# Expert blocks of 32 rows in four column tiles, with the down product one block late

### What does this kernel compute?

```python
def hier_moe(h, ...):                      # h: (n, 1024)
    g_sel = argmax(h @ wr_g + br_g)        # one of 4 groups
    top_val, top_idx = top_k(e_in, 2)      # two of the 4 experts of that group
    combine = ...                          # (n, 16), two entries a row that aren't zero
    for e in range(16):
        hid = silu(h @ w_gate[e]) * (h @ w_up[e])     # 1024 -> 512
        y = y + (hid @ w_down[e]) * combine[:, e:e + 1]
```

### Which lines change?

The block has 32 rows, so the experts' rows are filled up to multiples of 32. The first half of a block (gate and up) goes into one PSUM bank in four column tiles of 32: gate columns 0 to 255, gate 256 to 511, up 0 to 255, up 256 to 511. The silu and the product are one instruction each on 64 partitions and 256 columns; the hidden rows are turned in two transposes. The down product is in four column tiles of 256 columns and is made one block late, behind the next block's first half; its result is stored one block lower in `hbuf`. The finished block is stored with one DMA, with 1 KB pieces, and the transfers of even and odd blocks count on two semaphores, so that those of two blocks are in flight. The number of blocks of a layer is made even.

```diff
-BLOCK = 64
+BLOCK = 32
-MAX_BLOCKS = 2 * N_TOK // BLOCK + N_EXP
+MAX_BLOCKS = 2 * N_TOK // BLOCK + 2 * N_EXP
...
 (TensorE)
-                            for half in range(2):
-                                cols = slice(256 * half, 256 * half + 256)
-                                for k in range(KD):
-                                    pe.matmul(gu[half][0:64, 0:256], hgt[:, k, :], wg[:, k, cols], start=(k == 0),
-                                              stop=(k == KD - 1), tile_position=(0, 0))
-                                    mm = pe.matmul(gu[half][64:128, 0:256], hgt[:, k, :], wu[:, k, cols],
-                                                   start=(k == 0), stop=(k == KD - 1), tile_position=(0, 64))
-                                mm.then_inc(gu_full[l], 1)
-                            turn_hidden(g, 0)
-                            turn_rows(g + 1)
-                            turn_hidden(g, 1)
...
+                def down(wd):
+                    for m in range(4):
+                        for j in range(4):
+                            mm = pe.matmul(yb[32 * j:32 * j + 32, 0:256], hidt[:, m % 2, BLOCK * (m // 2):BLOCK * (m // 2 + 1)],
+                                           wd[:, m, 256 * j:256 * j + 256], start=(m == 0), stop=(m == 3),
+                                           tile_position=(0, 32 * j))
+                    mm.then_inc(y_full[l], 1)
...
+                def first_half(g, v):
+                    wg, wu = [expert_weights(s, 8) for s in expert_slots(l, v)[:2]]
+                    pe.wait_ge(hgt_ready[l], g + 1)
+                    for k in range(KD):
+                        for j, w in enumerate((wg, wg, wu, wu)):
+                            mm = pe.matmul(gu[32 * j:32 * j + 32, 0:256], hgt[:, k, :],
+                                           w[:, k, 256 * (j % 2):256 * (j % 2) + 256], start=(k == 0),
+                                           stop=(k == KD - 1), tile_position=(0, 32 * j))
+                    mm.then_inc(gu_full[l], 1)
+                    turn_rows(g + 1)
...
+                    with pe.Fori(0, more) as i:
+                        first_half(first + i + 1, v)
+                        down_before(first + i + 1, v)
+                        turn_hidden(first + i + 1)
+                    if not last:
+                        weights_landed(four + (v + 1) // 4, (v + 1) % 4)
+                        first_half(end, (v + 1) % 4)
+                    down_before(end, v)
+                    if not last:
+                        turn_hidden(end)
...
 (ScalarE)
+                with act.Fori(0, n_pairs) as pair:
+                    for j in range(2):
+                        g = 2 * pair + j
+                        act.wait_ge(gu_full[l], g + 1)
+                        act.activation(sg[0:2 * BLOCK, :], bank[1][0:2 * BLOCK, 0:256], ACT.Silu).then_inc(sg_ready[l], 1)
+                        act.wait_ge(hgt_full[l], g + 2)
+                        act.copy(hgt[:, :, :], bank[0][:, 0:KD * BLOCK].rearrange("p (k r) -> p k r", k=KD)
+                                 ).then_inc(hgt_ready[l], 1)
-                    act.wait_ge(rows_moved[l], 48 * g + 48)
+                        act.wait_ge(rows_moved[j][l], 32 * pair + 16)
+                        act.sem_inc(rows_ok[l], 1)
+                        act.wait_ge(y_ready[l], g + 1)
-                    for h in range(2):
-                        act.dma_start(hbuf[bass.ds(g * BLOCK, BLOCK), 512 * h:512 * h + 512],
-                                      y_ring[BLOCK * h:BLOCK * h + BLOCK, bass.ds((g % Y_BUFS) * 512, 512)]
-                                      ).then_inc(rows_moved[l], 16)
-                    act.dma_start(hg_ring[0:BLOCK, bass.ds((g % HG_AHEAD) * D, D)],
-                                  hbuf[bass.ds((g + HG_AHEAD) * BLOCK, BLOCK), :]).then_inc(rows_moved[l], 16)
+                        act.dma_start(hbuf[bass.ds(g * BLOCK, BLOCK), :].rearrange("r (q n) -> q r n", q=4),
+                                      y_ring[:, bass.ds(((g + 3) % Y_BUFS) * 256, 256)]).then_inc(rows_moved[j][l], 16)
+                        act.dma_start(hg_ring[0:BLOCK, bass.ds((g % HG_AHEAD) * D, D)],
+                                      hbuf[bass.ds((g + 1 + HG_AHEAD) * BLOCK, BLOCK), :]).then_inc(rows_moved[j][l], 16)
...
 (VectorE, in the loop over the blocks)
+                    dve.wait_ge(sg_ready[l], g + 1)
+                    dve.tensor_tensor(hid[0:2 * BLOCK, :], sg[0:2 * BLOCK, :], bank[1][2 * BLOCK:4 * BLOCK, 0:256],
+                                      ALU.mult).then_inc(hid_ready[l], 1)
                     dve.wait_ge(y_full[l], g + 1)
                     dve.sem_inc(dve_steps, 1)
+                    dve.tensor_copy(y_ring[:, bass.ds(((g + 3) % Y_BUFS) * 256, 256)], bank[3][:, 0:256]
+                                    ).then_inc(y_ready[l], 1)
+                    dve.wait_ge(hidt_full[l], g + 1)
+                    dve.tensor_copy(hidt[:, :, :], bank[2][:, 0:4 * BLOCK].rearrange("p (k r) -> p k r", k=2)
+                                    ).then_inc(hidt_ready[l], 1)
+                    dve.wait_ge(hgt_full[l], g + 2)
+                    dve.wait_ge(rows_ok[l], g + 1)
+                    dve.sem_inc(dve_steps, 1)
+                    take_rows(bass.ds(((g + 2) % HG_AHEAD) * D, D))
```

More of the change, by code:

```diff
@@ L63, in constant_table @@
     t[:, C_IE:C_IE + N_EXP] = np.arange(N_EXP) - N_EXP
-    t[:, C_THR:C_THR + 7] = BLOCK * np.arange(1, 8)
+    t[:, C_THR:C_THR + 15] = BLOCK * np.arange(1, 16)
+    t[:, C_THR] = -1.0
+    t[:, C_EVEN:C_EVEN + 32] = 2 * np.arange(32)
     for dim, cc, ss in ((32, C_C16, C_S16), (64, C_C32, C_S32)):
@@ L347, in hybrid_block @@
         hg = carve(1024)
[L348 to L352, removed]
+        hgt = carve(KD * BLOCK).rearrange("p (k r) -> p k r", k=KD)
+        sg = carve(256)
+        hid = carve(256)
+        hidt = carve(4 * BLOCK).rearrange("p (k r) -> p k r", k=2)
+        y_ring = carve(Y_BUFS * 256)
         lg = carve(80)
-        rt = carve(1008)
+        rt = carve(1252)
         next_rows = big[:, 2048:4096].rearrange("p (a d) -> p a d", a=2)
         route_i = sb("route_i", [P, 2 * TILES], I32)
-        counts_i = sb("counts_i", [P, 3 * N_EXP + 1], I32)
+        counts_i = sb("counts_i", [P, 3 * N_EXP + 2], I32)
         wsel = sb("wsel", [P, 2, TILES])
@@ L421, in hybrid_block @@
         gates_in = sems("gates_in")
-        hg_first = sems("hg_first")
-        rows_moved = sems("rows_moved")
+        ends_moved = sems("ends_moved")
+        rows_moved = [sems(f"rows_moved_{j}") for j in range(2)]
         rows_ok = sems("rows_ok")
@@ L509, in wait_free @@
                 if kind == "w":
-                    eng.wait_ge(gu_full[l], 2 * end)
+                    eng.wait_ge(gu_full[l], end)
                 else:
-                    eng.wait_ge(y_full[l], end)
+                    eng.wait_ge(y_full[l], end + 1)
         def landed(eng, item):
@@ L562, in hybrid_block @@
         R_GM, R_GS, R_PG, R_CI, R_M1, R_I1, R_M2, R_I2, R_DM, R_E2, R_DEN, R_R = [528 + 4 * i for i in range(12)]
-        R_TOT, R_CMP, R_NB, R_PA, R_PB = 576, 640, 752, 768, 784
-        R_POS, R_RP, R_ROW, R_LOC = 800, 864, 928, 944
+        R_TOT, R_NB, R_PA, R_PB = 576, 752, 768, 784
+        R_POS, R_RP, R_ROW, R_LOC, R_CMP, R_ODD, R_PAIR = 800, 864, 928, 944, 1008, 1248, 1249
         def mod_rows_in(n):
@@ L671, in _ @@
                         sp.wait_ge(zeroed, 1)
-                        sp.dma_start(hbuf[part * n * BLOCK:(part + 1) * n * BLOCK, :]
-                                     .rearrange("(p a) (b n) -> p (a b) n", p=BLOCK, n=128),
-                                     zeros[0:BLOCK, :].unsqueeze(1).to_broadcast([BLOCK, n * 8, 128])
+                        sp.dma_start(hbuf[(1 + part * n) * BLOCK:(1 + (part + 1) * n) * BLOCK, :]
+                                     .rearrange("(p a) (b n) -> p (a b) n", a=8, n=128),
+                                     zeros[0:n * BLOCK // 8, :].unsqueeze(1).to_broadcast([n * BLOCK // 8, 64, 128])
                                      ).then_inc(hbuf_zero, 16)
@@ L683, in _ @@
                 load_weights(l, "w_down", 2, 2)
-                sp.wait_ge(hg_first[l], 16)
+                sp.wait_ge(ends_moved[l], 32)
                 load_weights(l, "w_down", 3, 3)
@@ L699, in _ @@
                                         max_val=MAX_BLOCKS)
-                    sp.wait_ge(gu_full[l], 2 * end)
+                    sp.wait_ge(gu_full[l], end)
                     load_weights(l, "w_gate", e, e % 4)
@@ L869, in experts @@
                 _, filled = slot_before[("exp", l)]
[L870 removed]
+                t_bank, gu, ht, yb = bank[0], bank[1], bank[2], bank[3]
                 def turn_rows(g):
@@ L879, in turn_rows, with turn_hidden @@
                     mm.then_inc(hgt_full[l], 1)
-                def turn_hidden(g, half):
-                    pe.wait_ge(hid_ready[l], 2 * g + (half + 1))
+                def turn_hidden(g):
```

(127 more changed lines are left out.)

20 lines of the change are left out of this document (8 added, 12 removed).

### Where does the old version spend its time?

One profiled execution on the slowest core, in us unless ns is written; L12 is line 12 of the kernel. 1 busy time (PEld: TensorE's weight loads), 2 busy tenths in 40 slices (PEclk: granted clock), 3 DMA queues, 4 the chain that ended last, 5 costly groups with the idle time before them and its releaser, 6 DMA issues.

```text
span 1386.6 us, 19232 instructions
## 1 busy us (share of the span) xinstructions
PE 1093.3 (79%) x7142; PEld 703.2 (51%) x7143; DVE 478.7 (35%) x885; ACT 362.1 (26%) x733; POOL 100.9 (7%) x96
## 2 busy tenths in 40 slices
PE   1698878988893699999999358799986588998880
PEld 0476665555443355545555147696644344544440
DVE  0661314665243122222222384215824122221123
ACT  1432104557211112212221241304732121211111
POOL 2100001000102000000000224320000000000001
PEclk9899989999996799999999767899997799999995
DMA  9813558998917497997989452218105799999963
GB/s 302 272 48 124 211 227 262 276 299 269 326 71 285 155 368 296 405 354 258 386 325 386 139 171 61 91 61 297 53 3 212 249 398 361 405 390 402 387 239 106
DMA packets 82984, 344.21 MB, mean 248 GB/s; under 512 B 9707, under 2 KB 38457, under 8 KB 60407
## 3 DMA queue, kind: packets, MB, share of 16 engines
q1 hardware_dynamic: 62646, 293.47, 56.7%
q0 software_dynamic: 9568, 25.94, 6.1%
q10 hardware_dynamic: 10720, 24.13, 5.7%
HBM read 315.56 MB, written 27.97 MB: 248 GB/s over the span
## 4 chain that ended last, share of the span: by engine, by line
PE 56%; DMA 18%; DVE 12%; issue 5%; ACT 4%; ACTq 2%; POOL 1%; SPq 1%; DVEq 0%; POOLq 0%
PE bank L913 14%; PE bank L775 9%; DMA big<-hbuf 8%; PE bank L927 8%; PE bank L864 6%; DMA ring<-in_w_up_dram 6%; PE bank L773 5%; PE bank L853 3%; DMA ring<-in_w_mod_dram 3%; PE bank L746 3%; PE bank L728 3%; PE bank L814 2%; PE bank L886 2%; ACTq L1225 1%; DVE big L1704 1%
## 5 line engine op out<-in xcount | busy, mean ns | idle before, releaser
L913 PE MATMUL bank<-ring,big 128*64 128x256 f32 x1344 | 313.4, 394 | 31.1 <-DMA ring<-in_w_up_dram 26.6
L915 PE MATMUL bank<-ring,big 128*64 128x256 f32 x1344 | 313.4, 394 | 0.0
L913 PEld LDWEIGHTS bank<-ring,big 128*64 128x64 f32 x1344 | 190.5, 143 | 155.7 <-issue 65.4
L915 PEld LDWEIGHTS bank<-ring,big 128*64 128x64 f32 x1344 | 190.5, 143 | 0.0
L775 PE MATMUL bank<-ring_parts,h_t_parts 128*128 128x384 f32 (+3 forms) x512 | 151.5, 376 | 25.8 <-DVE ring_parts L543 18.1
L1215 ACT ACT_TABLE_LOAD x42 | 53.9, 1283 | 339.3 <-issue 282.6
L775 PEld LDWEIGHTS bank<-ring_parts,h_t_parts 128*128 128x128 f32 x512 | 102.2, 208 | 40.1 <-issue 28.6
L1704 DVE TENSOR_TENSOR big<-big,bank 64x256 f32<-64x256 f32 x84 | 35.5, 423 | 193.2 <-ACT big L1215 191.9
L746 PE MATMUL bank<-cst,h_tok 128*128 128x128 f32 x368 | 58.7, 307 | 48.3 <-DVE h_tok L1258 39.9
L775 PE MATMUL bank<-ring_parts 128*128 128x384 f32 (+3 forms) x256 | 95.6, 374 | 0.0
L864 PE MATMUL bank<-ring,h_t 128*128 128x512 f32 x192 | 83.3, 593 | 0.8 <-ACT h_t L1158 0.8
(11 more groups left out here) (199 smaller groups left out, 1486.0 us busy)
## 6 DMA issues: line engine op xcount, KB each, us to landing
ring<-in_w_gate_dram SPq DMA_DIRECT2D x32, 2048.0 KB, 12.7
ring<-in_w_up_dram SPq DMA_DIRECT2D x32, 2048.0 KB, 18.1
ring<-in_w_mod_dram SPq DMA_DIRECT2D x24, 2048.0 KB, 16.7
ring<-in_w_down_dram SPq DMA_DIRECT2D x16, 2048.0 KB, 18.7
h_t<-in_w_down_dram SPq DMA_DIRECT2D x8, 2048.0 KB, 13.2
h_tok<-in_w_down_dram SPq DMA_DIRECT2D x8, 2048.0 KB, 14.2
big<-hbuf ACTq DMA_DIRECT2D x50, 256.0 KB, 9.5
hbuf<-big ACTq DMA_DIRECT2D x84, 128.0 KB, 7.1
```

Of the source, the lines that this page charges most:

```text
L913: pe.matmul(gu[half][0:64, 0:256], hgt[:, k, :], wg[:, k, cols], start=(k == 0), stop=(k == KD - 1), tile_position=(0, 0))
L915: mm = pe.matmul(gu[half][64:128, 0:256], hgt[:, k, :], wu[:, k, cols], start=(k == 0), stop=(k == KD - 1), tile_position=(0, 64))
```

### What were the times without the change?

| what | before |
|---|---|
| median of 3 runs | 1398.48 us |
| the profiled execution's own time / its span | 1388.46 us / 1386.6 us |
| first to last copy of a finished block (L1713, 42 blocks) | 479.5 to 1353.1 us |
| layer 0, first block's rows landed, in the chain of waits | 463.15 us |
| layer 0, last rows moved before the gather, in the chain | 779.26 us |
| layer 1, the same two points | 1089.60 and 1358.85 us |
| TensorE busy over the span | 1093.3 us (79%) |
| DMA, mean over the span | 248 GB/s |

### Faster or slower?

Slower: a run takes 12.5% more time than it did.

The changed kernel takes 1575.8 us (median of 4 runs, 1557.22 to 1579.61) against 1398.53 us before: a ratio of 1.1248, 95% interval 1.1154 to 1.1342. It is 12.5% slower; the prediction was 1360 us. The profiled execution has a span of 1577.7 us, 191.1 us longer than before. All medians and ratios here are of runs in the chip's faster state; of the two runs with the stores alone on 16 engines, the profiled one was in the slower state, so the stage lengths given for it are somewhat too long.

A forecast was written before the change was run, and what follows sets the result against it. The prediction took TensorE to bound the experts of layer 0, nearly level with DMA after the change, and DMA those of layer 1. Its sum was 1398 - 36 - 6 + 3 = 1359, rounded to 1360 us, range 1334 to 1390.

The forecast's parts named there:

- 6 us off those of layer 1: Layer 1's expert stage: stays bound by DMA; 3 MB less of block traffic give some 6 us.
- 3 us for routing and a store: Whole kernel: routing and one more store take back 3 us of the gain.
- The price of a block, 6.5 us with four column tiles: TensorE, expert blocks: 16 slots of 0.21 us take 3.4 us, down 1.7 us; with shortened transposes an estimated 6.5 us.
- The forecast's named way to a slower kernel: Expert blocks: a slot costs 0.42 us, layer 0 takes 460 us, kernel near 1540 us; slower by over 0.5% had chance 0.10.
- A transfer of rows takes 13 us, so two in flight give 6.5 us a block, "just short of the bound": Row transfers of the expert blocks: one of 13 us now holds two blocks, 6.5 us each, just short of the bound.
- Only the expert stages change, but for 3 us: Whole kernel: the sum changes the two expert stages by 36 and 6 us, and adds only 3 us besides.
- About 40 and 24 blocks: Expert stages: about 24 and 18 blocks become about 40 and 24 of 32 rows, by half a block of padding an expert.
- 156 us of TensorE in layer 1: Layer 1's expert stage: TensorE's need for 24 blocks of 6.5 us, with the stage bound by DMA.
- Transposes and gaps are all that comes on top: Price of a block: beyond gate, up and down, the rest of its time is transposes and gaps.
- Layer 0 in 280 us, 36 us less: Layer 0's expert stage: TensorE's 260 us and DMA's 255 us are level but won't mesh fully, so about 280 us.

### Why was the prediction wrong?

The prediction was 1360 us, and the kernel took 1575.8 us. Its sum took 36 us off the experts of layer 0 and 6 us off those of layer 1, and added 3 us for routing and a store; in the trace these stages grew by 34 and 58 us, and the part ahead of them by 103 us. The main cause of the outcome is that two kinds of DMA got an outermost dimension that puts them on 4 of the 16 DMA engines. With only the zero fills spread again the kernel took 1495.4 us, with the stores too 1433.5 us: 142 of the 177 us lost. A further 30 us went when TensorE's loop was cut from the code of four experts to that of two (1403.3 us). The last 5 us are the distance to the kernel before.

- **The price of a block, 6.5 us with four column tiles: right.** The trace shows 3.6 us for the first half, 1.9 us for down and 6.5 us from one first half to the next. The forecast's named way to a slower kernel, a slot of 0.42 us and some 1540 us in all, did not happen: a slot takes 0.22 us, and that 1540 us lie near the measured time is chance. The Trainium skill, "TensorE: Matmul & The Clock Gate", Part 3 on packing small matmuls, gives three 32-column tiles a speedup of 2.38; here four tiles took the time of one slot, so the trace agrees that they run together.
- **A transfer of rows takes 13 us, so two in flight give 6.5 us a block, "just short of the bound": this step failed.** The 13 us came from the kernel before, whose stores use 16 engines. The new store has the four column tiles outermost and runs on four, with 32 pieces of 1 KB on each instead of 8. In the block followed above 22 us passed from the store's issue to the copy of the next rows, and TensorE stood waiting for them. With the fills spread, the stores on 16 engines made the kernel 62 us faster (1495.4 to 1433.5 us), and stores on 2, 4 and 16 engines made the two expert stages 763, 695 and 632 us long in sum.
- **Only the expert stages change, but for 3 us: wrong, and it was the largest single term.** The sum put the zero fill at nothing without a reason. The new buffer is filled with 68 rows outermost instead of 64. That is 4 engines instead of 16, 43 to 50 us for the 2 MB behind each of the fills, and a first expert stage that starts 103 us late (96 us of it came back with the fills spread, 80 us of the kernel's time).
- **About 40 and 24 blocks: 40 in layer 0, but 34 in layer 1.** A threshold of the block count is set to -1, which gives every expert at least two blocks; with 16 experts that is 32 at the least. Those ten blocks are 65 us of TensorE by the 6.5 us a block. The forecast's 156 us of TensorE in layer 1 should have been 221 us, and the block traffic there fell by some 0.5 MB and not by 3.
- **Transposes and gaps are all that comes on top: wrong.** An expert now has its code twice, in the loop over its blocks and behind it. By the matmuls and weight loads of the diff that is some 1,700 instructions for the loop of four experts, against some 740 before. With fills and stores on 16 engines, 29 instruction packets were loaded from 480 to 780 us, and TensorE waited 39.6 us for nothing that the profile shows ("issue"); with a loop of two experts it was 6 packets and 27.4 us, and the kernel was 30 us faster. The Trainium skill, "Runtime: NRT & Kernel Launch", section "Instruction fetch mechanics", says that a taken branch out of the code that is held stalls the engine while a block of 16 KB is loaded; the trace agrees, with a wait of 8.2 us at a new expert, during which two such packets came in. When the loop of the kernel before was unrolled, so that its code ran in a straight line, 11 packets instead of two came in without one such wait.
- **Layer 0 in 280 us, 36 us less: never reached.** With fills and stores on 16 engines and the loop of two experts it is 312.6 us, near the 316.1 us before. A sum shows why: 40 blocks of 6.5 us are 260 us, the waits at the experts' starts 27 us, and eight first halves took about 5.4 instead of 3.6 us, another 14 us: 301 us. In layer 1 it is 34 blocks, 32 us of waits and 14 slow first halves, 221 + 32 + 24 = 277 us, against 287.6 measured; there the DMA engines were busy for 0.98 of the time from 1110 to 1350 us as well, so both were near their limit. So the smaller blocks do pay on TensorE by their smaller padding (24 blocks of 13.3 us were 319 us in layer 0, 40 of 6.5 us are 260), and the costlier change of experts takes most of it back. Why each expert's start costs 1 to 2.8 us when no code is loaded (its register loads, or the branch) was not separated; the kernel before, which also loads registers and enters a loop at each expert, shows no such wait from 480 to 780 us.

### What carries over to other kernels?

When a diff changes a shape, look at the outermost dimension of every DMA that depends on it, also of fills that nobody thinks of: 64 to 68 rows cost 80 us here, more than any term of the forecast. A latency read from one trace holds only for a transfer that is cut in the same way; the completion packets of a transfer tell how many engines it uses, and a landing time missing from the profile is a hint. And count the smallest number of blocks that the loop allows, and the instructions that it has to hold, before pricing smaller blocks by padding alone.

### What did the runs show of the hardware?

- A fill of 512-byte pieces on 4 engines not only runs at about 60 GB/s but holds up the queue behind it: SyncE was occupied for 35 to 44 us with the two loads of weights behind a fill, against 13 to 14 us with the fill on 16 engines, and 2 MB of weights took up to 49.5 us.
- Four column tiles of 32 columns with 256 moving columns each keep the pace of two tiles of 64: 0.22 against 0.21 us a slot.
- TensorE's loop of some 1,700 instructions (matmuls and weight loads alone) was loaded again and again (29 packets of 16 KB in 300 us), one of some 850 was not (6), nor one of some 740 (2).
- Stores of the same bytes on 2, 4 and 16 engines beside the stream of weights made the expert stages 763, 695 and 632 us long in sum; on 2 engines ScalarE also stood in an issue for 8.58 us.
- After a wait of 8.2 us the granted clock was 0.58 over the next first half, which took 6.1 instead of 3.6 us: the wait cost 10.7 us, not 8.2.
